# Rearranging the starts and ends of stages in a three-block fp32 kernel

## The edit

The first half of the first weights goes out ahead of everything on SyncE, with a semaphore of its own; the 13 small parameter loads move from ScalarE's queue to SyncE's, behind the first unit. In the first unit on a new operand (`wide_of_new`, six times) the products with `a_hi` run first and wait for `a_hi` alone, those with `a_lo` follow; a new layer's first unit waits for one copy-out fewer. Chunks 1 to 3 of x or mem are turned between the halves of that unit, and x tile by tile. In the last output projection of a block, tile 0 of the last 512 columns signals by itself. y is multiplied by its norm's weights as it is added up, so that one operation per tile and chunk follows the RMS norm, where two stood. The attention's scaling and gating are one operation. The sums of squares of x move to a later place on ScalarE.

```diff
             def first_unit(w):
-                for j in range(4):
+                def mem(j):
...
+                view = raw[0][:, :].rearrange("p (k c) -> p k c", k=KB)
+                rows = [w[P * k:P * (k + 1), 0:COL] for k in range(KB)]
+                sp.dma_start(view[:, 0:2, :], w[0:2 * P, 0:COL].rearrange("(k p) c -> p k c", p=P)).then_inc(s["first_half"], 16)
+                mem(0)
+                for k in (2, 3):
+                    sp.dma_start(view[:, k, :], rows[k]).then_inc(raw_loaded[0], 16)
+                for j in range(1, 4):
+                    mem(j)
                     load(0, j,
...
+            def parameters():   # on SyncE, after first_unit; were on ScalarE
...
+            def sub_of_new(m, j, pair, start, stop, between, rounded, split):
+                for q in (2 * j, 2 * j + 1):
+                    pe.wait_ge(lo_ready, 8 * m + q + 1)
+                    rounded(q)
+                    for t in range(TT):
+                        for k in range(2):
...
+                            pe.matmul(acc[pair][t][:, :], a_hi[:, at:at + P], w_h, start=start and block == 0, stop=False)
+                            pe.matmul(acc[pair][t][:, :], a_hi[:, at:at + P], w_l, start=False, stop=False)
+                    split(q)
+                    for t in range(TT):
+                        for k in range(2):
...
+                            mm = pe.matmul(acc[pair][t][:, :], a_lo[:, at:at + P], w_h, start=False, stop=stop and block == KB - 1)
+                    mm.then_inc(sub_used, 1)
+                    if between:
+                        between(q)
...
+            def wide_of_new(m, pair, taken, added, between, phase, count):
...
+                for j in range(4):
+                    sub_of_new(m, j, pair, j == 0, j == 3, between,
+                               lambda f: pe.wait_ge(a_hi_in, 8 * count + f + 1), lambda f: in_place(phase, f"f{f}"))
...
+                        if early and q == 2 * j + 1 and t == 0:
+                            mm.then_inc(s["first_tile"], 1)
...
             def turn_x(phase, src, norms, c):
-                for f in (2 * c, 2 * c + 1):
+                fs = (2 * c, 2 * c + 1)
+                to = [take(phase, f"f{f}") for f in fs]
+                for t in range(TT):
                     if norms:
-                        pe.wait_ge(s["x_final"], 8 * norms - 6 + 2 * c)
-                    turn(phase, f"f{f}", 0, ...)
+                        pe.wait_ge(s["x_final"], 8 * norms - 8 + 2 * c + t + 1)
+                    for f, (dst, done) in zip(fs, to):
...
                     if first:
-                        wide(at, pair, wq, 0, first_steps, placed(placing))
+                        wide_of_new(at, pair, wq - 1, 0, first_steps, placing, count)
...
             def y_square_sums(n, b, between=lambda c: None):
                 for c in range(4):
-                    act.wait_ge(out_added, 2 * (4 * b + c + 1))
                     for t in range(TT):
+                        act.wait_ge(out_added, 2 * (4 * b + c) + t + 1)
...
             act.wait_ge(s["ones_made"], 3)
-            for c in range(4):
+            act.activation(small[:, 254:255], ones[:, 0:1], ACT.Copy)
+            act.wait_ge(s["first_half"], 16)
+            act.activation(whi[0][:, :], raw[0][:, 0:HALF], ACT.Copy).then_inc(hi_ready, 1)
+            for f in (0, 1):
+                a_part(f, "mem0", 0)
+            act.wait_ge(raw_loaded[0], 32)
+            act.activation(whi[1][:, :], raw[0][:, HALF:2 * HALF], ACT.Copy).then_inc(hi_ready, 1)
+            half(U_KV0, 2)
+            half(U_KV0, 3)
+            for c in (1, 2, 3):
                 a_part(2 * c, "mem0", 0)
                 a_part(2 * c + 1, "mem0", 0)
-                half(U_KV0, 2 * c)
-                half(U_KV0, 2 * c + 1)
+                if c < 3:
+                    half(U_KV0, 2 * c + 2)
+                    half(U_KV0, 2 * c + 3)
...
-                        last = ts(pi[:, c * SEQ:(c + 1) * SEQ], b[:, h * SEQ:(h + 1) * SEQ], small[:, 124 + c:125 + c], None, MUL)
+                        last = stt(out=br[:, at], in0=b[:, h * SEQ:(h + 1) * SEQ], scalar=small[:, 124 + c:125 + c], in1=zs[:, at],
+                                   op0=MUL, op1=MUL)
                     last.then_inc(done, 1)
                 dve.drain()
-                gated(i, att, g, w + 2 * g + 1, pi[:, :])
+                dve.tensor_copy(small[:, 250:251], br[:, 0:1]).then_inc(s["branch_ready"], 1)
...
+                for t in range(TT):
+                    add(m, 3, 0, x_sb, (t,), 1 + n_att // 2)
+                    column_stats(3, (t,))
...
+            def weigh(c, w):
+                dve.drain()
+                for t in range(TT):
+                    at = slice(t * D + c * COL, t * D + (c + 1) * COL)
+                    tt(weighted[:, at], y_sb[:, at], w[:, c * COL:(c + 1) * COL], MUL)
+
+            def last_adds(m, pair, w, spread_rows, early):
+                for j in range(4):
+                    if j < 3:
+                        add(m, j, pair, y_sb)
+                    else:
+                        for t in range(TT):
+                            add(m, 3, pair, y_sb, (t,), early)
+                    if j == 0:
+                        dve.wait_ge(s["rows_spread"], spread_rows)
+                    weigh(j, w)
...
                 def chunk(c):
-                    xs, ys = ([buf[:, t * D + c * COL:t * D + (c + 1) * COL] for t in range(TT)] for buf in (x_sb, y_sb))
                     for t in range(TT):
-                        stt(out=ys[t], in0=ys[t], scalar=inverse_rms(n)[:, t:t + 1], in1=w[:, c * COL:(c + 1) * COL],
-                            op0=MUL, op1=MUL)
-                    dve.drain()
-                    for t in range(TT):
-                        tt(xs[t], xs[t], ys[t], ADD).then_inc(done, 1)
+                        at = slice(t * D + c * COL, t * D + (c + 1) * COL)
+                        stt(out=x_sb[:, at], in0=weighted[:, at], scalar=inverse_rms(n)[:, t:t + 1], in1=x_sb[:, at],
+                            op0=MUL, op1=ADD).then_inc(done, 1)
```

More of the change, by code:

```diff
@@ L218, in build @@
             "branch_ready": "a group's gated output, to be turned",
+            "first_half": "the first half of the first weights",
+            "first_tile": "tile 0 of the last columns of a block",
             "cols_ready": "parameters' columns are copied out",
@@ L324, in first_unit @@
                          (lambda v: v[:, 2:4, :], w[COL * j + 256:COL * j + COL, 0:COL]))
+            def parameters():
+                at = 0
+                for src in (ret_g[0], gdn_g[0], pool_b[0].rearrange("w c -> (w c)"), pool_scale[0],
+                            lb_logits.rearrange("l c -> (l c)"), hgrn_w[0], mix_pre[0], mlp_pre[0]):
+                    rows = src.rearrange("(r p) -> r p", p=P)
+                    sp.dma_start(zs[at:at + rows.shape[0], 0:P], rows).then_inc(s["rows_loaded"], 16)
+                    at += rows.shape[0]
+                for i in range(2):
+                    for j in range(2):
+                        src = conv_w[0][2 * i + j].rearrange("(r p) -> r p", p=P)
+                        sp.dma_start(zs[48 * j:48 * j + 48, (i + 1) * P:(i + 2) * P], src).then_inc(s["rows_loaded"], 16)
+                sp.dma_start(pos_sb[:, :], pos_in[0].rearrange("(t p) -> p t", p=P), allow_slow_non_contiguous=True).then_inc(s["pos_loaded"], 16)
             def kv_units(m, layer):
@@ L329, in kv_units @@
                         first_unit(w_kv[0])
+                        parameters()
                     else:
@@ L399, in loads, with sub @@
                 return lambda q: step(q // 2) if q % 2 else None
-            def sub(m, j, hi_t, lo_t, block0, pair, start, stop, between):
+            def sub_of_new(m, j, pair, start, stop, between, rounded, split):
[4 more added lines that the diff above has]
+                        for k in range(2):
+                            block = (q % 2) * 2 + k
+                            at = (4 * j + block) * SEQ + t * P
+                            w_h, w_l = (w[q % 4][:, k * COL:(k + 1) * COL] for w in (whi, wlo))
+                            pe.matmul(acc[pair][t][:, :], a_hi[:, at:at + P], w_h, start=start and block == 0, stop=False)
[3 more added lines that the diff above has]
+                        for k in range(2):
+                            block = (q % 2) * 2 + k
+                            at = (4 * j + block) * SEQ + t * P
+                            w_h = whi[q % 4][:, k * COL:(k + 1) * COL]
+                            mm = pe.matmul(acc[pair][t][:, :], a_lo[:, at:at + P], w_h, start=False, stop=stop and block == KB - 1)
[3 more added lines that the diff above has]
+            def wide_of_new(m, pair, taken, added, between, phase, count):
+                if not (isinstance(taken, int) and taken == 0):
+                    pe.wait_ge(wide_taken, 2 * taken)
+                if not (isinstance(added, int) and added <= 0):
```

(84 more changed lines are left out.)

63 lines of the change are left out of this document (30 added, 33 removed).

## The computation

```python
for i in range(DEPTH):                      # two blocks
    kv = mem @ w_kv[i]                      # 256 x 2048 by 2048 x 2048
    tok, mq, z = branch_i(x, w_in[i])       # retention or gated delta rule
    mem_out = attention(mq, kv)
    y = (concat([tok, mem_out]) * silu(z)) @ w_out[i]
    x = layer_norm(ALPHA * x + y, ln_g[i], ln_b[i])
h = rmsnorm(x, norm_mix_pre)
mix = concat([pool(h @ w_in), hgrn(h @ w_in)]) @ w_out_2
x = x + rmsnorm(mix, norm_mix_post)
h = rmsnorm(x, norm_mlp_pre)
ff = square(relu(h @ w_mlp_in)) @ w_mlp_out
x = x + rmsnorm(ff, norm_mlp_post)
```

## Baseline

| what | before |
|---|---|
| time, median of 3 runs | 2984.68 us (2983.3 to 2985.7) |
| the profiled execution's own time | 2984.35 us |
| its span in the profile | 2982.5 us |
| busy, TensorE (PE) | 2908.5 us (98%) |
| busy, GpSimd (POOL) | 2368.5 us (79%) |
| busy, ScalarE (ACT) | 1379.2 us (46%) |
| busy, VectorE (DVE) | 1020.7 us (34%) |
| mean granted TensorE clock | 0.992 of full speed |
| PE busy in 0 to 20, 20 to 40, 40 to 60 us | 8.32, 16.13, 19.29 us |
| PE busy in 1850 to 1870 us (start of h2) | 12.41 us, clock 0.74 |
| PE busy in 2240 to 2260 us (start of h3) | 13.22 us, clock 0.83 |
| PE busy in 2960 to 2983 us (end) | 5.51 us, clock 0.67 |

### Profiler output for the unedited kernel

How to read it: one execution, slowest core, us unless ns; L and a number is a source line. 1 busy time by engine, 2 the same in 40 slices (tenths; PEclk the granted TensorE clock), 3 DMA queues, 4 the chain that set the end, 5 groups by cost and what they waited for, 6 DMA issues and landing times.

```text
span 2982.5 us, 40484 instructions
## 1 busy us (share of the span) xinstructions
PE 2908.5 (98%) x14151; PEld 2440.8 (82%) x14151; DVE 1020.7 (34%) x1597; ACT 1379.2 (46%) x1832; POOL 2368.5 (79%) x1831
## 2 busy tenths in 40 slices
PE   7999999999999999999999998999998999999997
PEld 6788888888887888888888887888887888888886
DVE  2123223221143433334334213477423332332333
ACT  4444444444444463553545344545445444444443
POOL 6889898898787665756657687788887898899996
PEclk9999999999999999999999999999999999999999
DMA  7555555555554443444344355444554565565563
GB/s 251 174 173 189 182 187 173 182 186 170 179 204 153 150 142 123 153 135 149 129 134 156 114 169 198 141 141 155 195 170 156 186 196 186 187 197 187 183 197 113
DMA packets 284340, 502.77 MB, mean 169 GB/s; under 512 B 18005, under 2 KB 68646, under 8 KB 283174
## 3 DMA queue, kind: packets, MB, share of 16 engines
q1 hardware_dynamic: 274880, 482.40, 49.4%
q10 hardware_dynamic: 9318, 18.39, 1.7%
HBM read 498.61 MB, written 2.12 MB: 168 GB/s over the span
## 4 chain that ended last, share of the span: by engine, by line
POOL 43%; PE 32%; issue 23%; POOLq 1%; DVE 0%; ACT 0%; DVEq 0%
POOL wlo L389 43%; PE acc L412 10%; PE acc L414 10%; PE acc L413 10%; PE bank L471 1%; POOLq L387 0%; PE bank L734 0%; PE bank L715 0%; POOLq L384 0%; DVE kv L2181 0%; DVE x_sb L2185 0%; DVEq L2183 0%; ACT whi L1019 0%; DVE br L1760 0%; DVE big L2011 0%
## 5 line engine op out<-in xcount | busy, mean ns | idle before, releaser
L389 POOL TENSOR_TENSOR wlo<-raw,whi 128x512 fp32r<-128x512 f32 x1824 | 2368.1, 1334 | 589.3 <-ACT whi L1019 582.6
L1019 ACT ACTIVATE whi<-raw 128x1024 fp32r<-128x1024 f32 x912 | 956.5, 1061 | 947.9 <-PE acc L414 944.7
L412 PE MATMUL acc<-whi,a_lo 128*128 128x512 f32 x2656 | 1060.9, 399 | 23.9 <-POOL wlo L389 18.2
L414 PE MATMUL acc<-whi,a_hi 128*128 128x512 f32 x2656 | 1040.4, 392 | 0.0
L413 PE MATMUL acc<-wlo,a_hi 128*128 128x512 f32 x2656 | 1039.2, 391 | 0.0
L412 PEld LDWEIGHTS acc<-whi,a_lo 128*128 128x128 f32 x2656 | 501.8, 189 | 134.3 <-POOL wlo L389 15.6
L414 PEld LDWEIGHTS acc<-whi,a_hi 128*128 128x128 f32 x2656 | 501.5, 189 | 107.3
L413 PEld LDWEIGHTS acc<-wlo,a_hi 128*128 128x128 f32 x2656 | 502.4, 189 | 98.6
L412 PE MATMUL acc<-whi,b_lo 128*128 128x512 f32 x992 | 392.4, 396 | 0.0
L414 PE MATMUL acc<-whi,b_hi 128*128 128x512 f32 x992 | 386.5, 390 | 0.0
L413 PE MATMUL acc<-wlo,b_hi 128*128 128x512 f32 x992 | 386.1, 389 | 0.0
(11 more groups left out here) (279 smaller groups left out, 1798.2 us busy)
## 6 DMA issues: line engine op xcount, KB each, us to landing
raw<-in_w_in_ret SPq DMA_DIRECT2D x176, 512.0 KB, 4.3
raw<-in_w_in_gdn SPq DMA_DIRECT2D x176, 512.0 KB, 4.3
raw<-in_w_out SPq DMA_DIRECT2D x160, 512.0 KB, 4.5
raw<-in_w_mlp_in SPq DMA_DIRECT2D x128, 512.0 KB, 4.2
raw<-in_w_mlp_out SPq DMA_DIRECT2D x128, 512.0 KB, 4.4
raw<-in_w_in SPq DMA_DIRECT2D x80, 512.0 KB, 4.5
raw<-in_w_mem_kv SPq DMA_DIRECT2D x64, 512.0 KB, 4.8
cb<-log_decays ACTq DMA_DIRECT2D x6, 512.0 KB, 5.4
```

Source lines behind the costliest of these rows:

```text
L389: part = pool.tensor_tensor(wlo[q % 4][:, c], raw_half[:, c], whi[q % 4][:, c].bitcast(f32), ALU.subtract)
L412: pe.matmul(dst, l, w_h, start=start and block == 0, stop=False)
L414: mm = pe.matmul(dst, h, w_h, start=False, stop=stop and block == KB - 1)
L1019: act.activation(whi[q % 4][:, :], raw[j][:, (q % 2) * HALF:(q % 2 + 1) * HALF], ACT.Copy).then_inc(hi_ready, 1)
```

## Forecast, written ahead of the run

TensorE was taken as the bound, busy 2908.5 of 2982.5 us, leaving 74 us idle to reach. Terms 7 + 5.4 + 2 + 4 + 5 + 5 = 28.4 us, 27 kept, took 2984.7 to 2958 us, between 2949 and 2967.

## On the chip

Faster: a run takes 1.0% less time than it did.

| what | before | after |
|---|---|---|
| time, median of 4 runs | 2983.99 us (2982.99 to 2985.70) | 2954.01 us (2950.75 to 2955.94) |
| ratio, with its 95% interval | | 0.9897 (0.9885 to 0.9910) |
| span of the profiled execution | 2982.5 us | 2952.8 us |
| PE busy | 2908.5 us | 2904.2 us |
| mean granted TensorE clock | 0.992 | 0.994 |

The kernel is 30.0 us faster, 1.0%. PE issues the same 14151 matmuls and loses less time between them. These are PE's waits over the span after the change (waiter <- releaser: us in total, times, longest us); L546 is now the turn of x, L2153 and L2271 the last operation on x in the layer norm and the RMS norm, L470 and L436 the first products of an ordinary unit and of a unit on a new operand.

What follows compares the result with a forecast made beforehand.

Steps and rivals of the forecast that it cites:

- start of the kernel: First 60 us: first product at about 8.5 us instead of 13.62 and fewer gaps behind it, 7 us less.
- wait ahead of a layer's first unit: A new layer's first unit no longer waits for the other pair of banks' copy: 5.4 us in two waits, all gone.
- attention's output: Gated attention output, awaited 4.2 us in two waits: one operation fewer takes about 2 us.
- start of h2: PE's 6.9 us wait and turns: tile 0 early, turned after one operation, one chunk turned instead of two; about 4 us.
- start of h3: PE's 6.9 us wait and turns: tile 0 early, turned after one operation, one chunk turned instead of two; 5 us.
- tail behind the last product: Kernel's end: two passes per chunk become one, 5 us; tile 0 early 0.5 more, closer stores about 0.5 back.
- 1.4 held back: 27 of 28.4 us kept: ScalarE and GpSimd may delay shortened units, and PE runs slowly just after a gap.
- strongest way to no gain: ScalarE's new orders and SyncE's parameter loads starve units behind new operands: 2984 us; within 0.2% had chance 0.03.

## Review

### Why the prediction was right, and where it was not

The forecast was 2958 us, between 2949 and 2967, and faster with a chance of 0.95; the kernel took 2954.01 us. The main cause has three parts. At the start of the kernel TensorE (PE) gets to its products 5 us sooner and waits less between them. Ahead of the first unit (4 MB of weights) of each of the two layers it no longer stands still for 2.7 us, and no longer runs at half its clock afterwards. And behind the final product VectorE makes half as many passes. With the wait ahead of each layer's first unit put back alone, 10.2 us of the 30.0 gained were lost; with the start put back alone, 9.4; with y weighted behind the norm again, 4.6 (in four executions that spread over 8 us; the tail itself grew by 4.8). Together that is 24.2 of 30.0 us. The rest, the attention's output and the starts of h2 and h3 (the first unit on x behind the second layer norm and behind the RMS norm), is read from PE's position alone: the end of its k-th matmul in the traces before and after, each counted from the start of its span.

| step | forecast | measured | by |
|---|---|---|---|
| start of the kernel | 7 | 8.5 | PE's position at 70 us; 9.4 by putting it back |
| wait ahead of a layer's first unit | 5.4 | 9.3 | PE's position; 10.2 by putting it back |
| attention's output | 2 | 3.3 | PE's position |
| start of h2 | 4 | 2.4 | PE's position |
| start of h3 | 5 | -0.4 | PE's position |
| tail behind the last product | 5 | 6.1 | span and last product |

The sum, 28.4 us less 1.4 held back, came close to 30.0 because steps that were too small and steps that were too large made up for each other. That it came so close is luck. The forecast also said that the 74 us in which PE was idle are all that the change can reach, and that left something out: of the 29.7 us of span gained, 4.3 are busy time, which fell from 2908.5 to 2904.2 us with the same 14151 matmuls.

**The layers' first units: right mechanism, term too small.** A new layer's first unit waited until the other pair of accumulator banks had been copied out, 2.7 us in each of the two layers. The gain was taken as these 5.4 us. What failed is that the wait was priced by its own length. Each was followed by 3.4 us at 1.2 GHz (mean clock 0.79 over 8 us), in which the products take twice as long; the removal of both is worth 9.3 us. With the wait put back but filled with products that nobody reads, the clock stayed at 1.00 and each place cost 3.2 us instead of 5.9 and 4.8. The Trainium skill, in "TensorE: Matmul & The Clock Gate" (Part 1: The HAM clock gate), says that a gate on the array's clock is set by how busy the array has been, with 1.2 GHz after idleness and 2.4 GHz after steady work. By that rule, the trace agrees: it shows the two levels, and the lower one only behind a wait or a stall. The forecast did mention that PE runs slowly behind a gap, but only as a loss of the change, not as a part of what it removes.

**The attention's output: right mechanism, term too small.** Waits of 4.2 us in two became 1.0, and 3.3 us were gained. One operation fewer was expected to bring 2; the one that is gone is the multiplication over the whole tile, as the scaling now writes the gated tile directly. Here the clock had no part: it was 1.00 behind both waits of 2.1 us before.

**The start: right.** The first product was forecast at about 8.5 us, an estimate without working, and ran at 8.54 (before: 13.62). Fewer gaps behind it brought PE to 11.3 us ahead in the second unit, and 2.8 of them went back at 58 us, where PE now waits 2.6 us for the low part of the weights. In the trace after, ScalarE stands ahead of that for 4.0 us, until VectorE has the rotation's angles, and VectorE has waited 15.7 us for the masks and frequencies to land; it could use them 6.5 us sooner than before (at 41.6 instead of 48.1 us), while PE was 11.3 us ahead. That this chain is the cause was read from the trace and not tried.

**h2 and h3: the step that failed.** 9 us were forecast there and 2.0 came. Three things were missed.

First, the clock. PE's first real product comes sooner after the last product of the stage before (at h3 8.8 us after its end instead of 11.0), but the stretch at 1.2 GHz lasts as long at h2 (10.2 us) and longer at h3 (10.2 us instead of 6.8). At h3 it now covers the first 12 products, which take 5.3 us, where before it covered the turns and hardly a product; at h2 it covers 3.9 us of products instead of 3.0. PE at h3 before the change, first turn, second chunk and first product:

```profile
2246.22 1.94 PE L471 MATMUL bank<-cst,x_sb 128*128 128x128 f32 x8 [6.92 <-DVE x_sb L2185]
2248.72 1.97 PE L471 MATMUL bank<-cst,x_sb 128*128 128x128 f32 x8 [0.55 <-DVE x_sb L2185]
2250.34 0.77 PE L412 MATMUL acc<-whi,a_lo 128*128 128x512 f32 x1
```

And after the change:

```profile
2221.09 1.09 PE L546 MATMUL bank<-cst,x_sb 128*128 128x128 f32 x4 [5.46 <-DVE x_sb L2271]
2222.68 1.12 PE L546 MATMUL bank<-cst,x_sb 128*128 128x128 f32 x4 [0.50 <-DVE x_sb L2271]
2224.44 0.77 PE L436 MATMUL acc<-whi,a_hi 128*128 128x512 f32 x1 [0.65 <-ACT a_hi L1136]
...
2229.70 1.39 PE L546 MATMUL bank<-cst,x_sb 128*128 128x128 f32 x8
```

With PE kept busy all through both places by products that nobody reads, the clock stayed at 1.00 and PE gained 4.3 us there over the changed kernel. How much the clock takes differs between executions: in three other profiled ones, of kernels that have h2 and h3 as after the change, PE gained 1.4, 1.5 and 2.7 us at h2 and 0.7, 0.8 and 1.1 at h3. So both places together gained 2.0 to 3.7 us, and the -0.4 at h3 is in part where the slow stretch fell in one execution.

Second, a moved turn is not a removed one: the 8 turns of the second chunk of x (1.4 us at 2229.70, 1.0 at full clock) were counted as gone and stand between the products of the first halves of weights instead.

Third, the weighting of y, whose time ahead of the norm the forecast put at nothing. The last two tiles are weighted ahead of the norm's first reduction, and at h3 they took 2.8 us while GpSimd was at work, against 1.3 at the end of the kernel, where it was not; the squares that the reduction waits for were ready 1.3 us earlier. VectorE at h3 after the change:

```profile
2216.44 2.83 DVE L2247 TENSOR_TENSOR big<-kv,big 128x512 f32<-128x512 f32 x2
2219.20 0.15 DVE L2264 TENSOR_REDUCE small<-small 128x2 f32<-128x8 f32 x1
```

So the first turn waits 5.5 us instead of 6.9, and not less. With the weighting put back behind the norm PE's first turn waited 6.2 us, but its distance to the changed kernel was the same behind h3 as ahead of it: what one pass less gives there, weighting ahead and the clock take.

**The tail: right.** From the last product to the end of the span it took 17.0 us before and 10.9 after, 4.8 of the difference by the weighting ahead (with it put back alone the tail was that much longer). The other 1.3 were not tried by themselves. At the end GpSimd is idle and the weighting is cheap, which is why the same edit pays there and not at h3.

The forecast's strongest way to no gain, halves and parameter loads that starve the first units, did not show: the longest wait of PE for the low part of the weights was 6.4 us before and is 2.6 us after.

What stays open: 1.9 us were gained at about 1420 us, where a wait of 1.9 us before was followed by a stretch at 1.2 GHz (mean clock 0.72 over 6 us) and one of 1.6 us after was not; no edit of the change explains it, and other runs show such a stretch there or not, so it counts as spread. The same holds for the 1.0 us lost in HGRN and pooling, where the same wait of 2.4 us was followed by 6.8 us at 1.2 GHz instead of 3.4.

### What to carry to other kernels

Price an idle stretch of TensorE by its own length and by the slow stretch that may follow it: here 2.7 us of waiting cost 4.6, while two waits of 2.1 us cost no more than their own length. That also means that a wait that is only shortened, not removed, may give little back, for the slow clock then covers real products, so the first choice is a wait that need not be there at all (here, one for the other pair of banks). Work moved off VectorE's last chain pays only where its new place is really idle: look at what GpSimd does there.

### What the runs showed of the hardware that was not expected

- A short wait can cost nearly twice its length. Waits of 2.72 us were followed by 3.4 us at 1.2 GHz, both in the kernel before; the wait of 2.6 us (once 2.45) at 58 us, which the kernel after and all experiments but the restored start have, was followed by one in two of six profiled executions (mean clock 0.83 over 10 us) and not in the other four (1.00). So nearly the same gap costs or doesn't from one execution to the next, by 1.3 to 1.4 us here.
- VectorE's multiplication of two SBUF tiles takes up to 3.7 times as long beside GpSimd. The timeline of VectorE near the end of the kernel after shows the same pair of operations three times; GpSimd works without a pause from 2923.2 to 2935.9 us and is idle from there (no run changed GpSimd's work alone):

```profile
2927.03 4.76 DVE L2247 TENSOR_TENSOR big<-kv,big 128x512 f32<-128x512 f32 x2
...
2933.08 3.37 DVE L2247 TENSOR_TENSOR big<-kv,big 128x512 f32<-128x512 f32 x2
...
2937.90 1.30 DVE L2247 TENSOR_TENSOR big<-kv,big 128x512 f32<-128x512 f32 x2
```

  The Trainium skill, in "SBUF — State Buffer" (Who interferes with whom), says that a VectorE instruction with two SBUF inputs contends with a GpSimd instruction that reads SBUF, as its second input comes through a read interface that the two share. By that rule, the trace agrees: the additions of L1809, which read one operand from the accumulator banks, took 1.27 to 1.29 us for two on either side.
